# Weight pieces stored as four blocks and read in runs of 4 KB a partition instead of 16 KB

## The chip, the cores and the metric

The kernel runs on the eight cores of one Trainium2 chip, each with its own instruction streams: TensorE (PE, with its weight loads as PEld), VectorE (DVE), ScalarE (ACT), GpSimd (POOL) and SyncE (SP). 16 DMA engines of a core copy from the chip's main memory into its on-chip memory of 128 partitions; SP issues plain copies on one queue and POOL the row gathers on another. The metric is the device time of one launch in microseconds, that of the slowest core. Cores 0 to 3 are one die, 4 to 7 the other.

## The reference

One step of a two-layer backbone in float32 on 128 context tokens and 256 latent tokens of width 1024. Layer 0 mixes by attention and pooling, layer 1 by a gated width-3 convolution. Six modulation vectors a layer come from `silu(cond) @ mod_w` (1024 x 6144). After every mixer stands an expert mixer, whose rows are picked by product keys for each token (cut to what matters here):

```python
q = (xb @ wq).reshape(PEER_BLOCK, PEER_HEADS, 2, PEER_DK)
s = jnp.einsum("nhpk,pek->nhpe", q, subkeys)
sv, si = lax.top_k(s, PEER_TOPK)
...
idx = i1 * PEER_NKEYS + i2
act = jax.nn.gelu(jnp.einsum("nhed,nd->nhe", U[idx], xb), approximate=False)
return jnp.einsum("nhe,nhed->nd", g * act, V[idx])
```

8 heads by 16 experts make 128 rows of U and of V for each token, which differ from token to token. They have to come from main memory by a gather.

## The kernel before, in words

A core owns 48 of the 384 tokens (and computes two neighbours of them in layer 0). It reads every weight once, by itself. So two streams run into a core:

- **The weight stream.** All weight matrices are cut into pieces of 2 MB, 128 partitions of 4096 numbers each (`PIECE`), 44 of them in the tensor `weights`, and one piece of 1 MB (`kv`) in `w_kv`. The list `STREAM` sets their order, and SP issues them in that order (L371), each as soon as its buffer is free. Buffers are the four of `RINGB`, two more made of the gather buffer `GBUF` while no gather needs it, and `AREA_A`. Names such as `m0.0` are modulation matrices (layer, vector), `gc`, `hh`, `gb` and `c_out` those of layer 1's convolution mixer, and `wq1.0` to `wq1.3` the four quarters of layer 1's query projection. Matmuls consume a piece in `wide_block` (L457), `quarter_block` (L490) and `queries` (L654), and the last of each counts `ring_used` up, which frees the buffer.
- **The gathers.** A gather (L418) brings for 128 pairs of token and expert a row of U and one of V, which lie side by side: 128 rows of 8 KB, 1 MB. There are 50 in layer 0 and 48 in layer 1, over six buffers. POOL issues one when the item six before it is used up (`v_used`, L736). Each item goes through a dot product on DVE (L1200), three small ACT steps (L911 to L913) and four matmuls (L736). The first gather of a layer waits for the picked indices (L1145), which come at the end of a chain of projections (L654), key scores (L675) and top-k steps.

Between the two gather stages lies layer 1's mixer: PE works through `m1.2`, `gc`, `hh`, `gb`, `m1.4`, `c_out` and `m1.3`, then `wq1.0`, each of which needs the output of the one before or of layer 0. During layer 0's gathers PE also consumes `m1.0`, `m1.1`, `m0.5` and half of `m1.2` at fixed items (`BESIDE`). `hh` is the first piece that waits for the gather stage to give buffers back: for `AREA_A` after the item `AREA_ITEM` (L367), and for the parts of `GBUF` after the last items that use them (L369).

In memory a piece is one array of 128 by 4096 numbers, a partition's 16 KB in one run.

Of the kernel before, what the change touches and what calls it, by code (L numbers as in the profile page):

```python
# [24 lines left out]
P = 128  # L25
D = 1024
HALF = D // 2
KC = D // P
KH = KC // 2
# [41 lines left out]
PIECE0, DONE, BLOCK_BANK, BLOCK_USE = {}, {}, {}, {}  # L71
# [33 lines left out]
def spare_rows(b):  # L105

    at = GATHERS - HELD * (RING + SPARE - b)
    return range(at, at + HELD)


def last_item(b):

    return max(i for i in range(LAST0 + 1 - GATHERS, LAST0 + 1) if i % GATHERS in spare_rows(b))
# [10 lines left out]
def _buffers():  # L124


    last = {b: -1 - b for b in range(AREA + 1)}
    buffer, before = [], []
    leaving = [AREA] + sorted(range(RING, AREA), key=last_item)
    for n in range(PIECES):  # L130
        if n in PLACED:
            b = PLACED[n]
        elif n == OF_RING:
            b = min(range(RING), key=last.get)
        elif n >= REFILL and leaving:
            b = leaving.pop(0)
        else:
            spare = n < PIECE0["m1.0"] or REFILL <= n < PIECE0["wq1.1"]
            area = REFILL <= n < PIECE0["wq1.0"]
            b = min((x for x in last if x < RING or (area if x == AREA else spare)), key=last.get)  # L140
        buffer.append(b)
        before.append(last[b])
        last[b] = n
    return buffer, before


BUFFER, BEFORE = _buffers()
# [53 lines left out]
def build_step(nc, x_all, x_own, weights, w_kv, w_pool, subkeys, cache_k, cache_v, par, small, qk_gain, table,  # L201
               peer_uv, y_own, k_own, v_own):
    ctx = ExitStack()
    with ctx:
# [5 lines left out]
        def sem(name):  # L210
            if name not in sems:
                sems[name] = ctx.enter_context(nc.semaphore(name))
            return sems[name]
# [96 lines left out]
        ring_in = [sem(f"ring_in{i}") for i in range(AREA + 1)]  # L310
# [5 lines left out]
        def piece_buffer(n):  # L316
            b = BUFFER[n]
            if b < RING:
                return RINGB[:, b, :]
            if b == AREA:  # L320
                return AREA_A[:, :]
            at = spare_rows(b).start
            return GBUF[:, at:at + HELD, :].rearrange("p a b -> p (a b)")
# [31 lines left out]
        @block.sync  # L355
        def _(sp):
            for t in range(TILES):
                sp.dma_start(XA[:, t, :], x_all[t * P:t * P + P, :]).then_inc(x_in[t], 16)
            for n in range(PIECES):
                if n == PIECE0["kv"]:  # L360
                    sp.dma_start(TAB[:, TABLE_EARLY:], table[:, TABLE_EARLY:]).then_inc(sem("table_rest"), 16)
                if BEFORE[n] >= 0:
                    sp.wait_ge(ring_used, BEFORE[n] + 1)
                if n == IN_AREA:
                    sp.wait_ge(sem("probs_turned"), KB)
                if n >= REFILL and BUFFER[n] == AREA:
                    sp.wait_ge(sem("dots_made"), AREA_ITEM + 1)  # L367
                elif n >= REFILL and BUFFER[n] >= RING:
                    sp.wait_ge(sem("v_used"), last_item(BUFFER[n]) + 1)  # L369
                dst, src = piece_buffer(n), w_kv if n == PIECE0["kv"] else weights[n - (n > PIECE0["kv"]), :, :]  # L370
                sp.dma_start(dst[:, 0:src.shape[1]], src).then_inc(ring_in[BUFFER[n]], 16)  # L371
                if n == PIECE0["pool"]:

                    for dst, src in ((QKG[:, :, :], qk_gain), (KT[:, NALL:KEYS], cache_k), (VS[:, KB - 1, :], cache_v),
                                     (WPOOL[:, :, :], w_pool), (X[:, :], x_own), (SKT[:, :, :], subkeys)):
                        sp.dma_start(dst, src).then_inc(sem("operands_in"), 16)
            sp.wait_ge(sem("y_made"), 1)
            sp.dma_start(y_own, H[:, :]).then_inc(sem("out_done"), 16)
            sp.wait_ge(sem("out_done"), 16 * 3)
# [368 lines left out]
        def _(act):  # L748
# [89 lines left out]
            for l in range(LAYERS):  # L838
# [60 lines left out]
                for i in mine:  # L899
                    _, j, h, g = ITEMS[i]  # L900
                    at, s = i - mine[0], i % GATHERS
                    if at == FOURTH_AT:
                        queries(3)
                        turn_queries(3)
                        key_scores(3)
                    act.wait_ge(sem("dots_made"), i + 1)
                    if g == FULL:
                        band, gate = NEAR_BAND, NEAR_RES[:, j // 2, 1:2]
                    else:
                        band, gate = BAND[:, ROWS - GROUP * (g + 1):2 * ROWS - GROUP * (g + 1)], GATE[:, j, h, g:g + 1]  # L910
                    own.do(A.activation(GEL[:, s:s + 1], DOT[:, s:s + 1], ACT.Gelu))  # L911
                    own.do(A.activation(GEL[:, s:s + 1], GEL[:, s:s + 1], ACT.Copy, scale=gate))  # L912
                    A.activation(WM[:, s, :], band, ACT.Copy, scale=GEL[:, s:s + 1]).then_inc(sem("weights_made"), 1)  # L913
                    if at in ROWS_AT and ROWS_AT[at] < GROUPS - l:
                        token_rows(ROWS_AT[at])
                    for j in range(2, PARTS):
                        if at == PICKS_AT[j - 1][2]:
                            gates(j)
                    if at in TAKE_AT[l] and TAKE_AT[l][at][3] != str(SCALE1):
                        take_modulation(TAKE_AT[l][at])  # L920
# [6 lines left out]
        def _(dve):  # L927
# [103 lines left out]
            for x, turned, _, sine in turns:  # L1031
                x, turned, sine = (v.rearrange("p s (a b c) -> p s a b c", a=2, b=2) for v in (x, turned, sine))
                for b in range(2):
                    own.mark(V.tensor_tensor(turned[:, :, :, b, :], x[:, :, :, 1 - b, :], sine[:, :, :, b, :], ALU.mult))
            own.wait()
            for x, _, cosine, _ in turns:
                own.mark(V.tensor_tensor(x, x, cosine, ALU.mult))
# [321 lines left out]
```

## Time and profile before

| what | value |
|---|---|
| runs | 629.38, 630.24 and 637.14 us; median 630.24 us |
| profiled execution, slowest core (5) | span 628.6 us from first to last instruction |
| the eight cores of that execution | spans 618.8 to 628.6 us |
| busy share of that span | PE 69%, DVE 40%, ACT 26%, POOL 17% |
| bytes moved | 200.43 MB, mean 319 GB/s |

The page has no device time of the profiled execution apart from its span; the median of the runs is 1.6 us above the span. In the strips of the page each digit or number stands for a fortieth of the span (15.7 us). A "packet" in the tables of DMA queues is one copied run, or one of the small writes that signal its end: a gather has 128 rows and 16 such writes, as has a weight piece. Queue q0 carries POOL's gathers, q1 what SP issues, q10 what ACT issues.

### The profile page before, as it was taken

Reading aid. Unit: us, or ns where it says so; the run is one execution under the profiler, and the core shown is the slowest. Engines: PE = TensorE matmul, PEld = TensorE weight load, DVE = VectorE, ACT = ScalarE, POOL = GpSimd, SP = SyncE. Lnnn points to the kernel's source line nnn. Section 1 sums busy time; section 2 is a strip of 40 time slices with the busy share of each in tenths; the row PEclk is TensorE's granted clock in tenths of the full one; section 3 lists DMA queues with packets and bytes.
Section 4 is the critical chain, followed back from the end, with each engine's and each line's share of the span. In section 5 each row is a group of like instructions: output and inputs, shape, how many; then the busy total and the mean of one; then the engine's idle time right before and its main releaser. Section 6 shows DMA issues by size and latency. Waiting matters only on the chain.

```text
span 628.6 us, 5096 instructions; the slowest of 8 cores (618.8 to 628.6 us)
## 1 busy us (share of the span) xinstructions
PE 433.7 (69%) x1753; PEld 143.7 (23%) x1753; DVE 251.8 (40%) x750; ACT 163.2 (26%) x435; POOL 109.1 (17%) x116
## 2 busy tenths in 40 slices
PE   0979989786685566384466838998746848666664
PEld 0427443343131011021001103233321302110000
DVE  0320441254742445372343112212565556674334
ACT  4111241132431321230222113001414332422223
POOL 0012000003222223132133000000032332433210
PEclk9988768786686777577555679998976857956556
DMA  8999999999999999999999999999969899999992
GB/s 240 337 328 332 335 331 340 340 328 320 324 330 336 327 339 337 328 322 331 336 331 334 326 339 335 322 344 327 317 194 320 303 308 336 338 344 336 330 343 85
DMA packets 22668, 200.43 MB, mean 319 GB/s; under 512 B 2666, under 2 KB 3274, under 8 KB 4338
## 3 DMA queue, kind: packets, MB, share of 16 engines
q0 software_dynamic: 14112, 102.77, 49.9%
q1 hardware_dynamic: 8064, 97.06, 45.3%
q10 hardware_dynamic: 466, 0.27, 0.3%
q8 instruction: 14, 0.23, 0.1%
q14 instruction: 12, 0.10, 0.0%
HBM read 199.78 MB, written 0.31 MB: 318 GB/s over the span
## 4 chain that ended last, share of the span: by engine, by line
DMA 44%; PE 33%; issue 8%; DVE 7%; ACT 5%; POOL 1%; SPq 1%; DVEq 0%; POOLq 0%; ACTq 0%
DMA GBUF<-peer_uv,IDX 37%; PE PS L457 12%; PE PS L736 7%; DMA RINGB<-weights 5%; DVE GBUF L1200 3%; DMA GBUF<-peer_uv,NEAR_IDX 2%; PE PS L654 2%; PE PS L547 2%; PE PS L433 2%; PE PS L490 1%; PE PS L565 1%; POOL GBUF L418 1%; PE PS L684 1%; ACT AREA_D L913 1%; ACT GEL L912 1%
## 5 line engine op out<-in xcount | busy, mean ns | idle before, releaser
L736 PE MATMUL PS<-GBUF,AREA_D 128*64 128x512 f32 x392 | 158.8, 915 | 133.7 <-ACT AREA_D L913 128.7
L418 POOL DMA_INDIRECT GBUF<-peer_uv,IDX x96 | 100.3, 1045 | 435.1 <-PE PS L736 217.9
L1200 DVE CUSTOM_DVE_ANT_0 GBUF<-GBUF,AREA_A 128x1024 f32<-128x1024 f32 x64 | 78.0, 1224 | 86.2 <-DMA GBUF<-peer_uv,IDX 86.1
L736 PEld LDWEIGHTS PS<-GBUF,AREA_D 128*64 128x64 f32 x392 | 27.6, 182 | 248.5 <-ACT AREA_D L913 224.4
L911 ACT ACTIVATE GEL<-DOT 128x1 f32<-128x1 f32 x98 | 19.7, 201 | 236.7 <-DVE DOT L1200 236.3
L457 PE MATMUL PS<-RINGB,CONDX 128*64 128x512 f32 x192 | 53.9, 710 | 1.6 <-DMA RINGB<-weights 1.6
L1200 DVE CUSTOM_DVE_ANT_0 GBUF<-GBUF,AREA_B 128x1024 f32<-128x1024 f32 x16 | 19.6, 1225 | 52.6 <-DMA GBUF<-peer_uv,IDX 52.6
L913 ACT ACTIVATE AREA_D<-TAB,GEL 128x64 f32<-128x64 f32 x98 | 34.1, 348 | 3.2
L1200 DVE CUSTOM_DVE_ANT_0 GBUF<-GBUF,AREA_C 128x1024 f32<-128x1024 f32 x16 | 19.6, 1226 | 35.7 <-DMA GBUF<-peer_uv,IDX 35.7
L912 ACT ACTIVATE GEL<-GEL,GATE 128x1 f32<-128x1 f32 x96 | 28.3, 294 | 3.1
L457 PEld LDWEIGHTS PS<-RINGB,CONDX 128*64 128x64 f32 x192 | 15.9, 167 | 42.7 <-issue 40.1
L433 PE MATMUL PS<-PAR,TAB 40*64 40x512 f32 x68 | 23.3, 797 | 0.0
L457 PE MATMUL PS<-RINGB,HT 128*64 128x512 f32 x96 | 22.2, 612 | 1.4 <-ACT HT L778 1.4
L654 PE MATMUL PS<-GBUF,HT 128*64 128x256 f32 x128 | 21.4, 508 | 1.4 <-ACT HT L778 1.4
L684 PE MATMUL PS<-H,EXPAND 64*128 64x512 f32 x52 | 18.6, 800 | 5.3 <-ACT AREA_A L877 5.3
L457 PE MATMUL PS<-GBUF,CONDX 128*64 128x512 f32 x80 | 19.4, 635 | 0.0
L654 PE MATMUL PS<-RINGB,HT 128*64 128x256 f32 x128 | 17.0, 425 | 0.0
L527 PE MATMUL PS<-TAB,AREA_A 128*128 128x128 f32 x24 | 4.4, 366 | 17.2 <-DVE AREA_A L988 17.2
L862 ACT ACTIVATE AREA_C<-PS 128x256 f32<-128x256 f32 x8 | 3.1, 383 | 50.5 <-PE PS L654 28.9
L1141 DVE TENSOR_TENSOR AREA_D<-PS,TAB 128x448 f32<-128x448 f32 (+1 forms) x8 | 4.7, 590 | 28.1 <-PE PS L693 28.1
L654 PEld LDWEIGHTS PS<-GBUF,HT 128*64 128x64 f32 x128 | 11.8, 182 | 10.1 <-issue 5.0
L954 DVE COPY ROW<-PS 128x512 f32<-128x512 f32 x4 | 2.8, 688 | 28.1 <-PE PS L457 28.1
(199 smaller groups left out, 433.2 us busy)
## 6 DMA issues: line engine op xcount, KB each, us to landing
RINGB<-weights SPq DMA_DIRECT2D x27, 2048.0 KB, 25.7
GBUF<-weights SPq DMA_DIRECT2D x14, 2048.0 KB, 23.9
AREA_A<-weights SPq DMA_DIRECT2D x3, 2048.0 KB, 17.5
AREA_A<-x_all SPq DMA_DIRECT2D x3, 512.0 KB, 8.3
GBUF<-peer_uv,IDX POOLq DMA_INDIRECT x96, 14.6
RINGB<-w_kv SPq DMA_DIRECT2D x1, 1024.0 KB, 36.4
TAB<-table SPq DMA_DIRECT2D x1, 895.5 KB, 33.6
WPOOL<-w_pool SPq DMA_DIRECT2D x1, 256.0 KB, 34.2
```

The source lines that it names most:

```text
L418: pool.indirect_dma_start(out=GBUF[:, i % GATHERS, :], out_offset=None, in_=peer_uv, in_offset=bass.IndirectOffsetOnAxis(ap=rows, axis=0))\
L433: ins = T.matmul(half_rows(bank, half), pick, PAR[:, :], start=True, stop=stop, tile_position=(0, ROWS * half))
L457: ins = T.matmul(half_rows(bank, half), lhs[:, k, :], piece_buffer(n)[:, at:at + HALF], start=bias is None and k == 0, stop=k == KC - 1, t ...
L490: ins = T.matmul(PS[QROWS * q:QROWS * (q + 1), bank, 0:QW], CONDX[:, k, PICK:ROWS], piece_buffer(n)[:, at:at + QW], start=False, stop=k == ...
L547: ins = T.matmul(PS[:, 4 + t, 0:256], HF[:, k, t * P:t * P + P], piece_buffer(n)[:, at:at + 256], start=k == 0, stop=k == KC - 1)
L654: ins = T.matmul(half_rows(BLOCK_BANK[name], half, slice(0, 2 * P)), HT[:, k, :], piece_buffer(n)[:, at:at + 2 * P], start=k == 0, stop=k ...
L684: ins = T.matmul(PS[:, 3 + half, :], EXPAND[T0:T0 + ROWS, g * P:g * P + P], H[T0:T0 + ROWS, :], start=True, stop=True, tile_position=(T0, 0))
L736: ins = T.matmul(half_rows(ACC_BANK, half), WM[:, i % GATHERS, :], GBUF[:, i % GATHERS, c0:c0 + HALF], start=at == 0, stop=i == mine[-1], ...
L911: own.do(A.activation(GEL[:, s:s + 1], DOT[:, s:s + 1], ACT.Gelu))
L912: own.do(A.activation(GEL[:, s:s + 1], GEL[:, s:s + 1], ACT.Copy, scale=gate))
L913: A.activation(WM[:, s, :], band, ACT.Copy, scale=GEL[:, s:s + 1]).then_inc(sem("weights_made"), 1)
L1200: V.tensor_tensor_reduce(out=rows, in0=rows, in1=XB[g][:, 0, :], scale=1.0, scalar=0.0, op0=ALU.mult, op1=ALU.add, accum_out=DOT[:, i % GA ...
```

## The change

The host cuts each of the 44 pieces of `weights` into four blocks. Block k holds the numbers 1024k to 1024k + 1023 of all 128 partitions, so it is 512 KB in one stretch, 4 KB a partition, and the four runs of a partition lie 512 KB apart. The copy on SP reads the blocks through a rearranged view and writes the same bytes to the same places of the same buffer. `w_kv`, all other loads, the order of the stream, every wait and every count stay as they are.

```diff
-                dst, src = piece_buffer(n), w_kv if n == PIECE0["kv"] else weights[n - (n > PIECE0["kv"]), :, :]
-                sp.dma_start(dst[:, 0:src.shape[1]], src).then_inc(ring_in[BUFFER[n]], 16)
+                if n == PIECE0["kv"]:
+                    dst, src = piece_buffer(n)[:, 0:2 * D], w_kv
+                else:
+                    dst = piece_buffer(n).rearrange("p (k d) -> p k d", d=D)
+                    src = weights[n - (n > PIECE0["kv"]), :, :, :].rearrange("k p d -> p k d")
+                sp.dma_start(dst, src).then_inc(ring_in[BUFFER[n]], 16)
...
-        "weights": np.stack(stream), "w_kv": columns(w_in[:, q_w:q_w + kv_w]),
+        "weights": np.stack([w.reshape(P, KH, D).transpose(1, 0, 2) for w in stream]), "w_kv": columns(w_in[:, q_w:q_w + kv_w]),
```

No instruction is added, taken away or moved on any engine. On SP at the start of the program, the first rows were before:

```order
L358 DMA AREA_A<-x_all 128x1024 x3
L371 DMA GBUF<-weights 128x4096 x3
L371 DMA RINGB<-weights 128x4096
L361 DMA TAB<-table 128x1791
L371 DMA RINGB<-w_kv 128x2048
L371 DMA RINGB<-weights 128x4096 x2
```

and are with the change, on the same engine:

```order
L358 DMA AREA_A<-x_all 128x1024 x3
L375 DMA GBUF<-weights 128x4x1024 x3
L375 DMA RINGB<-weights 128x4x1024
L361 DMA TAB<-table 128x1791
L375 DMA RINGB<-w_kv 128x2048
L375 DMA RINGB<-weights 128x4x1024 x2
```

The copies stand in the same order; only the shape of those from `weights` differs, 4 runs of 1024 numbers in each partition where there was one of 4096.

## Rows read from the trace of the kernel before

**Rows 1.** The page: span, busy time, and the strips of DMA share and rate.
```profile
span 628.6 us, 5096 instructions; the slowest of 8 cores (618.8 to 628.6 us)
PE 433.7 (69%) x1753; PEld 143.7 (23%) x1753; DVE 251.8 (40%) x750; ACT 163.2 (26%) x435; POOL 109.1 (17%) x116
DMA  8999999999999999999999999999969899999992
GB/s 240 337 328 332 335 331 340 340 328 320 324 330 336 327 339 337 328 322 331 336 331 334 326 339 335 322 344 327 317 194 320 303 308 336 338 344 336 330 343 85
```
**Rows 2.** DMA queues (packets, MB, share of 16 engines) in 384 to 430 us: weights alone.
```profile
q1 hardware_dynamic: 1049, 15.24, 99.8%
```
**Rows 3.** DMA queues in 540 to 600 us: gathers alone.
```profile
q0 software_dynamic: 2761, 20.13, 99.3%
```
**Rows 4.** DMA queues in 352 to 360 us: both streams.
```profile
q1 hardware_dynamic: 113, 1.82, 67.0%
q0 software_dynamic: 109, 0.84, 37.1%
```
**Rows 5.** DMA queues in 352 to 372.4 us: the last gathers of layer 0.
```profile
q0 software_dynamic: 166, 1.16, 19.4%
```
**Rows 6.** DMA queues in 3 to 8 us: mostly x_all, runs of 4 KB.
```profile
q1 hardware_dynamic: 289, 1.08, 69.1%
```
**Rows 7.** Windows of core 5: engines' busy us, TensorE clock, DMA share, GB/s at the end.
```profile
280.00:300.00 20.00, 9.20 (x38) 2.28 (x34) 6.34 (x14) 2.54 (x9) 6.83 (x6) 0.75 1.00 325
304.00:344.00 40.00, 24.25 (x50) 3.83 (x52) 16.04 (x26) 11.38 (x40) 12.09 (x13) 0.50 0.99 334
384.00:430.00 46.00, 44.46 (x200) 14.38 (x202) 8.87 (x16) 4.79 (x11) 0.00 (x0) 1.00 1.00 332
452.00:460.00 8.00, 5.36 (x24) 2.36 (x26) 4.43 (x20) 2.66 (x4) 0.83 (x1) 0.84 0.44 165
460.00:464.00 4.00, 2.74 (x22) 1.45 (x18) 3.56 (x25) 0.00 (x0) 2.92 (x5) 0.90 0.46 141
```
**Rows 8.** Chain that ended last (start us, us, what), around the end of layer 0.
```profile
343.74 28.70 DMA GBUF<-peer_uv,IDX
372.44 0.03 issue
...
374.80 2.00 PE PS L736 x4
```
**Rows 9.** Timeline of PE: start us, us, line, operation; three pieces used in layer 1.
```profile
429.93 3.60 PE L457 MATMUL PS<-GBUF,CONDX 128*64 128x512 f32 x16
...
436.37 5.36 PE L654 MATMUL PS<-GBUF,HT 128*64 128x256 f32 x32 [0.69 <-ACT HT L778]
...
443.83 3.67 PE L654 MATMUL PS<-RINGB,HT 128*64 128x256 f32 x32
```
**Rows 10.** Timeline of SP: issues of `hh` (first), `wq1.0` and `m1.5` (last).
```profile
346.48 0.33 SPq L371 DMA_DIRECT2D AREA_A<-weights  x1
404.41 0.33 SPq L371 DMA_DIRECT2D GBUF<-weights  x1
447.54 0.33 SPq L371 DMA_DIRECT2D RINGB<-weights  x1
```
**Rows 11.** DMA issues in 402 to 406 us (`wq1.0`): KB, us to landing.
```profile
GBUF<-weights SPq DMA_DIRECT2D x1, 2048.0 KB, 25.0
```
**Rows 12.** Timeline of POOL: the last gather of layer 0, the first of layer 1.
```profile
343.74 0.94 POOL L418 DMA_INDIRECT GBUF<-peer_uv,IDX  x1 [2.45 <-PE PS L736]
459.17 0.94 POOL L418 DMA_INDIRECT GBUF<-peer_uv,IDX  x1 [114.49 <-DVE IDX L1145]
```
**Rows 13.** Waits of PE for weights, in the whole span: us in total, times, longest.
```profile
PE PS L457 <- DMA RINGB<-weights: 1.6, 1, 1.6
```
**Rows 14.** Chain at the start of the program.
```profile
2.12 1.94 SPq L371
...
6.14 32.29 DMA RINGB<-weights
```

## The prediction

> **What bounds the kernel now.** The page comes first. No engine is busy for more than 69% of the span, while the strip of DMA share reads 9 in all slices but four and the rate lies between 303 and 344 GB/s in all but three [rows 1]. The reader is to see those three: the first slice, the slice of 194 GB/s at about 460 us, and the last. The kernel is bound by what the DMA engines bring, so a change is worth what it does to the rate, or to the time in which these engines have nothing to do.
>
> The DMA queues by stretches show what the rate depends on. Weights alone, in runs of 16 KB, move 332 GB/s: 1049 packets, 15.24 MB, 99.8% of 16 engines for 46 us, or 48.2 engine-us a MB [rows 2, 7]. Gathers alone, in runs of 8 KB at scattered places, take 99.3% of 16 times 60 us for 20.13 MB, or 47.4 engine-us a MB [rows 3]. Twice as many packets a MB cost nothing. Beside each other in 352 to 360 us, the two queues moved 113 and 109 packets, so they take turns one for one, and bytes went 1.82 to 0.84 MB [rows 4]: the stream with the long runs gets two thirds.
>
> The windows, the chain and the timelines show the hole at 460 us. In 452 to 464 us the core moved 8 x 165 + 4 x 141 kB = 1.88 MB, where 12 us at 332 GB/s are 3.98 MB: 2.10 MB, or **6.3 us**, are missing [rows 7]. The weight stream had run out (its last piece was issued at 447.54 us, when PE had used `wq1.1` and so given the buffer back [rows 9, 10]), and the first gather of layer 1 was issued at 459.17, after 114.49 us of waiting for indices [rows 12]. The indices stand at the end of a PE chain that starts with the end of layer 0, and that ends with its last gather, issued at 343.74 and landed 28.70 us later, at 372.44 [rows 8]. PE waited for weights for only 1.6 us in the whole span [rows 13].
>
> **The change part by part.** No instruction is added or moved; the 44 copies of `weights` carry four runs a partition. Three things can change.
>
> *Whose turn it is.* If the queues go on taking turns run by run, a turn of both is now 4 + 8 KB where it was 16 + 8 KB. Beside weights a gather gets two thirds of the rate, not one third, and its rows come in half the time. While both queues are full this only shifts bytes between them: the sum stays, and so does the time of the stage. It matters at the end of layer 0. From 352 us gathers had 1.16 MB left [rows 5] and needed until 372.44 us, 20.4 us, because `hh` and `gb` streamed beside them (`hh` was issued at 346.48, [rows 10]). At half the time for a turn they are through in 10.2 us, at about 362. The same weights then follow, at the same times as before, since the sum of both has not changed.
>
> So PE can start layer 1 10 us earlier, until it runs into its weights. The tightest piece is `wq1.0`: issued at 404.41, it landed 25.0 us later, at 429.4 us, and was used at 436.37 [rows 9 to 11]. It has 7.0 us to spare. The chain behind it then moves by 7.0 us, not by 10: indices at about 452.2 us in place of 459.17, `wq1.1` used at 436.8 in place of 443.83, and the last piece issued at about 440.5 in place of 447.54, so that the stream does not break off early. The first gather is issued while weights still flow, and the hole of 6.3 us closes. The missing bytes were all that it cost; from there on the gathers run at the rate of the DMA engines to the end. Gain 6.3 us. What is late next: PE will wait some us for `wq1.0`, and that costs nothing while DMA is full.
>
> In layer 0 itself, `m1.1` to `gc` land later, since they get a third. Their use is fixed to items, four to five items behind each other, and the page of waits names no wait for them [rows 13]; I cost this at nothing, covered by the four buffers of the ring. If that cover is short, PE stops in the middle of the items.
>
> *What a short run costs.* Nothing by rows 2 and 3, which compare 16 with 8 KB. The nearest row with 4 KB is that of 3 to 8 us, mostly `x_all`: 69.1% of 16 x 5 us for 1.08 MB, or 51.2 engine-us a MB [rows 6], 6% over the 48.2 of weights. It is a stretch in which copies begin, so it is an upper bound. The 44 pieces hold 92.3 MB, at 48.2 / 16 us a MB 278 us of all engines; 6% of it are 17 us. A gain isn't excluded either: runs of neighbouring partitions now lie closer together. The best slice of the strip, 344 GB/s against 332 [rows 1, 7], would be 3.5%, or 10 us. Between -10 and +17 I take +0.5 us, near the two long stretches, which hold 35 MB against the 1 MB of the other.
>
> *Longer company.* Weights beside gathers went at 325 GB/s in 280 to 300 us, gathers alone at 334 in 304 to 344 [rows 7], 2.7% apart. Between 150 and 343 us seven pieces (`m1.1`'s second to `gc`) come in beside gathers, 14.7 MB: at two thirds of 325 GB/s 68 us, at one third 136 us. 68 us more of company at 2.7% are 1.8 us; in 352 to 360 both together moved 2.66 MB, 332 GB/s [rows 4], which says 0. I take 1 us. On SP nothing waits for the issue of a copy.
>
> **Sum.** 628.6 - 6.3 + 0.5 + 1.0 = 623.8 us of span. The median of the runs stood 1.6 us above the profiled span, so I forecast **625.4 us**, 0.8% below the 630.24 of before.
>
> **The rivals.**
>
> *Nothing moves (630).* The turn may not be one run. The counts of rows 4 fit as well with turns of a whole engine's share of a copy: 8 runs of each and the small write behind them. Then the share of weights is 32 runs of 4 KB to 8 of 8 KB, two thirds as before, layer 0 ends at the same time and the hole stays. That gives 628.6 + 1.6 = 630, up to 632 with the small terms. The Trainium skill, "DMA: Bandwidth & Descriptors", section "Queues, rings and completion order", speaks for it: an engine goes round its queues by packets of some 9 to 17 descriptors and does not switch inside one. Against it stands only that nothing in the rows asks for a turn longer than a run. 15%.
>
> *Short runs lose rate (slower).* The four runs of a partition lie 512 KB apart, where 16 KB were read in one stretch. If each run then costs what rows 6 show, the 44 pieces take up to 17 us more, and slower weights eat the room of `wq1.0` as well, so that only part of the hole closes: 625.4 + 17 = 642 at the upper end, 634 for half of it. It decides against me as soon as weights alone move less than 332 x (1 - 6.3 / 278) = 324 GB/s. Against it stand the scattered rows of the gathers, which lose nothing. The Trainium skill (the same page, "Latency and other measured facts") has a measurement that points this way: copies with a row pitch of 512 KiB moved 207 GB/s where 214 were full. By that figure, as an estimate, weights would lose 3.3%, 9 us, and the sum would be 634. 17%.
>
> *Writing the copy down takes too long (slower).* SP was held 1.94 us by the first weight copy of 144 packets [rows 14]. A copy now has 512 + 16 = 528. If preparing them took in proportion, 7.1 us, it would be longer than the 6.3 us in which 2 MB move, and the pieces that stream alone (140 us before the first gather and 85 us in layer 1's mixer, at 6.3 us a piece 35 pieces) would cost 0.8 us each: 28 us, about 653. Against it: a later issue takes 0.33 us [rows 10]. 4%.
>
> *Neighbouring runs gain rate (faster).* Weights at 344 GB/s: 10 us less, and the hole closed, 615. Nothing in the profile shows that 16 KB runs are held back by their length. 10%.
>
> **How the numbers follow.** My own case has 54%, with a range of its own of 620 to 630. The range of 8 in 10 takes in the rival of 630, the lower half of the slower one and most of the faster one: 615 to 636. A measurement of this kernel can tell about 2% from no change, here 617.6 to 642.8 us. Faster by over 2%: most of the last rival, 8%. Slower by over 2%: the slow preparation and the far end of the rate rival, 7%. The rest, 85%, lies within 2%.
>
> **What would show it.** In the queues beside each other: packets still one for one, and q1 at about a third of the bytes; if weights keep two thirds, the first step is wrong. The last gather of layer 0 landing at 360 to 364 us, the first of layer 1 issued at 451 to 454, a new wait of PE for weights of a few us at L654, and no slice of the strip under 300 GB/s around 460 us. Weights alone in a stretch of layer 1's mixer at 330 to 334 GB/s; under 324 the sum turns. The first wait for weights ended at 6.14 + 32.29 = 38.4 us [rows 14]; by the upper bound of 6% it would end 2 us later, and if preparation binds, 3 us or more. What would make the forecast wrong: a lower rate of 4 KB runs, or a hole that only moves to another place, as PE waits longer for `wq1.0` than the 3 us that I allow for.

## The result: a little slower, and the profile after

Before, 21 runs between 626.28 and 641.08 us; with the change 21 runs between 632.45 and 643.03 us. Ratio 1.0085, 95% interval 1.0063 to 1.0107. (The medians, 637.14 and 634.78 us, stand the other way round only because more runs of before fell into the slower state of a whole die; the ratio compares undisturbed runs.) The forecast was 0.8% faster. The change is 0.85% slower on these runs; two later comparisons, on two chips, gave 0.9992 and 1.0036 (below).

The page of the changed kernel, slowest core 3, with the rows that answer to [rows 1]:

```profile
span 631.3 us, 5096 instructions; the slowest of 8 cores (621.1 to 631.3 us)
DMA  7999999999999999999999999999999899999991
GB/s 231 312 336 303 317 318 328 325 322 330 321 332 325 328 329 318 311 346 322 337 323 327 336 328 329 327 333 336 325 309 321 297 301 321 342 329 346 331 370 80
q0 software_dynamic: 14112, 102.77, 48.6%
q1 hardware_dynamic: 24960, 97.06, 47.2%
```

The slice that held 194 GB/s holds 309: the hole is gone. What is new are the slices two to nine, which fell from 328 to 340 GB/s to 303 to 336. Before, the same two queues read:

```profile
q0 software_dynamic: 14112, 102.77, 49.9%
q1 hardware_dynamic: 8064, 97.06, 45.3%
```

Shares times spans give the account for these two cores. The SP queue was busy for 0.453 x 628.6 = 284.8 us before and 0.472 x 631.3 = 298.0 us after, 13.2 us more for the same 97.06 MB. The gathers' queue went from 313.7 to 306.8 us, 6.9 us less. While both queues are full their packets' times overlap, so how the extra time divides between the two is rough; their sum is firmer. Together the DMA engines are busy 6.3 us longer and idle 3.6 us less, and 6.3 - 3.6 is the 2.7 us of span.

Windows of core 3, which answer to [rows 7] (the last columns are granted clock, DMA share and GB/s):

```profile
20.00:145.00 125.00, 99.21 (x628) 48.93 (x628) 33.90 (x110) 28.58 (x58) 6.72 (x14) 0.90 1.00 319
384.00:430.00 46.00, 44.52 (x196) 14.13 (x192) 8.53 (x16) 3.43 (x8) 0.00 (x0) 0.97 0.99 332
452.00:460.00 8.00, 5.13 (x22) 1.72 (x20) 3.06 (x11) 4.67 (x6) 0.00 (x0) 0.81 1.00 322
```

and core 5 of before in the first of these windows:

```profile
20.00:145.00 125.00, 110.61 (x628) 52.52 (x626) 33.64 (x109) 29.19 (x59) 6.72 (x14) 0.78 1.00 334
```

The DMA share is 1.00 in both, so the engines had work all the time and were slower at it: 319 against 334 GB/s in the first stage, where weights stream alone. In 384 to 430 us, also weights alone, these two cores differ by nothing, and the mean of the eight cores by 1.2% (335.0 and 331.0). In the first stage the eight cores' mean fell from 334.5 to 320.9, 4.1%.

The queues in 260 to 268 us, with both streams full, answer to [rows 4]:

```profile
q0 software_dynamic: 209, 1.51, 59.0%
q1 hardware_dynamic: 214, 0.81, 38.7%
```

Packets go in equal numbers as before, and the weights' part of the bytes is 0.81 of 2.32 MB, 35% where it was 68%. What PE of core 3 waited for weights:

```profile
PE PS L461 <- DMA RINGB<-weights: 3.8, 1, 3.8
PE PS L494 <- DMA AREA_A<-weights: 3.3, 1, 3.3
PE PS L494 <- DMA RINGB<-weights: 2.3, 1, 2.3
PE PS L461 <- DMA GBUF<-weights: 2.0, 1, 2.0
```

Three of the four waits lie before the first gather: in the first stage slower weights hold PE up. They are not to be set against the single 1.6 us of [rows 13]: that is core 5, and core 3 of the kernel before waited 5.4 us for weights, others up to 7.2. On the mean of the eight cores PE waited 4.4 us before and 11.1 us with the change. The first gather of layer 1 (POOL's timeline, against [rows 12]) and the issue of `hh` (SP's timeline, against [rows 10]):

```profile
461.70 0.94 POOL L422 DMA_INDIRECT GBUF<-peer_uv,IDX  x1 [107.19 <-DVE IDX L1149]
```

```profile
356.80 0.37 SPq L375 DMA_DIRECT2D AREA_A<-weights  x1
```

The first gather did not come earlier (459.17 before); the hole closed because weights still flow when it starts. `hh` was issued 10 us later, since the item that it waits for was reached later. So was the last gather of layer 0, here in the chain of the changed kernel (against [rows 8]):

```profile
353.49 17.60 DMA GBUF<-peer_uv,IDX
```

It was issued 9.75 us later and took 11.1 us less to land, so it landed at 371.09 us in place of 372.44. On the mean of the eight cores the last gather was issued at 341.7 us before and at 351.3 us with the change. Up to that issue SP's queue had brought 63.24 MB on core 5 before and on core 3 with the change, and all queues together ran at 328 GB/s before and at 320 with the change. Most of the delay arises in the first stage: by 145 us SP's queue of core 3 had brought 44.66 MB where that of core 5 before had brought 46.65, and 2.0 MB are 6 us. That is where the 10 us of the faster gathers went. What the turns did change is which bytes come late. When the last gather landed, SP's queue had brought 69.32 MB before and 65.98 MB with the change, and the 3.3 MB of weights put off by this are 10 us of transfers, enough to fill the hole.

### The profile page after: what moved, and what is told of

Same layout as the page of the kernel before. It is cut to its first block, busy times and chain, and to the rows that moved or that the text cites. A ratio compares the mean times of both kernels' runs of the same rounds, so it can differ in the third digit from the quotient of the medians.

```text
span 631.3 us, 5096 instructions; the slowest of 8 cores (621.1 to 631.3 us)
## 1 busy us (share of the span) xinstructions
PE 432.2 (68%) x1753; PEld 140.3 (22%) x1753; DVE 252.5 (40%) x750; ACT 163.3 (26%) x435; POOL 112.6 (18%) x116
## 3 DMA queue, kind: packets, MB, share of 16 engines
q1 hardware_dynamic: 24960, 97.06, 47.2%
## 4 chain that ended last, share of the span: by engine, by line
DMA 51%; PE 24%; DVE 8%; issue 7%; ACT 6%; SPq 1%; POOL 1%; DVEq 0%; POOLq 0%; ACTq 0%
DMA GBUF<-peer_uv,IDX 30%; PE PS L461 8%; DMA GBUF<-peer_uv,NEAR_IDX 7%; PE PS L740 6%; DMA RINGB<-weights 5%; DMA GBUF<-weights 5%; DMA AREA_A<-weights 4%; DVE GBUF L1204 3%; PE PS L658 2%; PE PS L551 2%; POOL GBUF L422 1%; PE PS L437 1%; SPq L375 1%; ACT AREA_D L917 1%; ACT GEL L916 1%
## 5 line engine op out<-in xcount | busy, mean ns | idle before, releaser
L740 PE MATMUL PS<-GBUF,AREA_D 128*64 128x512 f32 x392 | 163.8, 941 | 132.8 <-ACT AREA_D L917 130.9
L422 POOL DMA_INDIRECT GBUF<-peer_uv,IDX x96 | 103.1, 1074 | 438.0 <-PE PS L740 233.4
L461 PE MATMUL PS<-RINGB,CONDX 128*64 128x512 f32 x192 | 58.0, 758 | 3.8 <-DMA RINGB<-weights 3.8
L461 PE MATMUL PS<-GBUF,CONDX 128*64 128x512 f32 x80 | 18.0, 597 | 2.0 <-DMA GBUF<-weights 2.0
L658 PE MATMUL PS<-GBUF,HT 128*64 128x256 f32 x128 | 17.2, 429 | 1.4 <-ACT HT L782 1.4
L984 DVE TENSOR_TENSOR AREA_D<-PS,M 128x512 f32<-128x512 f32 x4 | 2.8, 692 | 25.5 <-PE PS L461 19.4
```

The costliest lines, as they stand in the source:

```text
L422: pool.indirect_dma_start(out=GBUF[:, i % GATHERS, :], out_offset=None, in_=peer_uv, in_offset=bass.IndirectOffsetOnAxis(ap=rows, axis=0))\
L461: ins = T.matmul(half_rows(bank, half), lhs[:, k, :], piece_buffer(n)[:, at:at + HALF], start=bias is None and k == 0, stop=k == KC - 1, t ...
L658: ins = T.matmul(half_rows(BLOCK_BANK[name], half, slice(0, 2 * P)), HT[:, k, :], piece_buffer(n)[:, at:at + 2 * P], start=k == 0, stop=k ...
L740: ins = T.matmul(half_rows(ACC_BANK, half), WM[:, i % GATHERS, :], GBUF[:, i % GATHERS, c0:c0 + HALF], start=at == 0, stop=i == mine[-1], ...
```

## The experiments

The theory after the result: the change does three things at once. Turns by runs close the hole (gain). A 4 KB run costs the DMA engines more time a byte wherever it lies (loss). And the 512 KB between a partition's four runs cost more on top (loss). The rival to the second was that only the place counts; the rival to all three, that the loss comes from the turns themselves. The main readings are rates of weights alone, as means over the eight cores' windows, and ratios of the time to that of the kernel before on the same chip.

All variants share a function that decides for each piece how many runs a partition has and where they lie; the lines that matter are shown, and `...` marks what is left out.

### Run length without the distance: `near4`

```diff
+        # a partition's runs one behind the other, GAP numbers apart, so that they stay separate runs
+        width = PIECE // runs
+        dst = dst.rearrange("p (k d) -> p k d", d=width)
+        return dst, src[0:P * runs * (width + GAP)].rearrange("(p k d) -> p k d", p=P, k=runs)[:, :, 0:width]
```

with `GAP` = 64 numbers, 256 bytes, and four runs for every piece. The gaps also move the partitions apart, from 16 to 17 KB.

> All 44 pieces in four runs of 4 KB a partition, as in the change, but a partition's four runs lie one behind the other in memory (256 bytes apart), so that only the length of the run differs from before, not the place. Run-cost theory (each run costs the DMA engine a fixed time wherever it lies): weights alone in 20 to 145 us move 321 GB/s as with the change (before: 334), the total is that of the change, ratio to before 1.005 to 1.011. Place theory (the four runs 512 KB apart are what costs): 333 to 335 GB/s in 20 to 145 us, the hole at 460 us closed, ratio 0.988 to 0.994.

Measured: ratio 0.9996 (0.9959 to 1.0034). 330.1 GB/s in 20 to 145 us, 332.9 in 384 to 430. That is neither theory alone. Run length does cost: 2.2% of the first stage against the 337.5 and 337.4 GB/s that 16 KB moved in later traces (`before2`, `late4`). That the distance costs as well, the pairs with padding below show. The windows' answer for one core:

```profile
20.00:145.00 125.00, 111.52 (x626) 52.71 (x624) 33.41 (x109) 29.01 (x58) 6.72 (x14) 0.78 1.00 330
```

### Another distance: `pad4`, and again as `pad4b`

```diff
+    src = src.rearrange("(k q) -> k q", k=runs)[:, 0:P * width].rearrange("k (p d) -> p k d", d=width) if PAD else \
+        src.rearrange("(k p d) -> p k d", k=runs, p=P)
...
+            w = np.concatenate([w.reshape(runs, -1), np.zeros((runs, PAD), np.float32)], axis=1)
```

with `PAD` = 1024 numbers, 4 KB.

> The change with 4 KB of padding behind each block, so that a partition's four runs lie 516 KB apart instead of 512 KB. Run-cost theory: nothing differs from the change, 321 GB/s in 20 to 145 us, ratio to before 1.005 to 1.011. Place theory: the power of two is broken, rate 326 GB/s or more in 20 to 145 us, ratio under 1.003.

Measured: ratio 0.9962 (0.9923 to 1.0001), 331.5 GB/s in 20 to 145 us and 333.4 in 384 to 430. As the place theory had it, though 16 KB still move more (337.4 GB/s in the first stage of `late4` on the same chip).

### The first stage alone, and the rest alone: `early4` and `late4`

```diff
+    return (4, False) if n < PIECE0["m1.1"] else (1, False)     # early4
+    return (4, False) if n >= REFILL else (1, False)            # late4
```

> Runs of 4 KB, 512 KB apart, for the pieces of the first stage alone (m0.0 to m1.0, 20 of 44), runs of 16 KB from m1.1 on, so the turns beside the gathers are those of before. If the loss sits in the first stage and the gain in the turns: first gather 3 to 4 us later than before on the mean of the cores, hole at 460 us open as before (5 to 7 us of idle DMA), ratio 1.005 to 1.009. If the loss comes from the turns beside gathers instead: ratio 0.998 to 1.003.

> The other half: runs of 16 KB up to gc, runs of 4 KB, 512 KB apart, for hh and all pieces behind it (18 of 44). If the turns close the hole: first stage as before (334 GB/s), last gather of layer 0 lands 7 to 10 us earlier, idle DMA around 460 us under 2 us, ratio 0.989 to 0.995. If the loss comes from the turns or lies evenly in all pieces: ratio 0.998 to 1.006.

Measured on one chip: `early4` 1.0028 (0.9982 to 1.0075), `late4` **0.9929** (0.9901 to 0.9958). The split is clear at its good end: the whole gain sits in the late pieces. These are 16 of 44, not 18 as the expectation says, and the 8 pieces from `m1.1` to `gc` are in 16 KB in both kernels. For `early4` the interval holds both expectations; its trace has the hole open and the first stage slow. Its first gather, which was to come 3 to 4 us later, is no measure of this: it came at 146.2 us on the mean of the cores, 147.0 in `late4`, whose first stage is that of before. The last gather of layer 0 is: issued at 340.9 us in `early4` and 337.5 in `late4`. The strips of rate of `early4`, then of `late4`:

```profile
GB/s 223 323 338 317 321 326 333 330 331 339 337 330 338 334 345 291 310 338 344 342 344 339 335 346 346 338 342 347 241 178 311 328 345 337 342 341 330 344 338 117
```

```profile
GB/s 248 340 331 339 346 339 344 322 345 288 306 347 325 344 344 343 334 319 359 333 336 338 331 324 329 333 327 332 328 333 343 327 329 315 319 343 342 338 364 55
```

The reader is to see the two slices of 241 and 178 GB/s, which have no partner in the second strip. First stage: 327.0 against 337.4 GB/s on the mean of the cores. In 384 to 430 us it is the other way round, 342.4 (16 KB) against 332.8 (4 KB). The time between issue and landing of layer 0's last gather shows the turns. In the chain of `early4`:

```profile
344.23 27.81 DMA GBUF<-peer_uv,IDX
```

and of `late4`:

```profile
339.00 17.69 DMA GBUF<-peer_uv,IDX
```

10.1 us less, where the prediction had 10.2. That they agree to 0.1 us is luck: the prediction counted from 352 us on only, and in the recorded pair the difference is 11.1 us (28.70 and 17.60).

### The kernels again, on one chip: `before2` and `change2`

> The kernel before once more, for its trace on the chip of its neighbours here: weights alone in 20 to 145 us at 334 to 338 GB/s on the mean of the cores, 2.5 to 9 us of idle DMA around 460 us, ratio to before 0.997 to 1.003 by every theory.

> The change once more, on the same chip as its neighbours here. If run length alone costs: 20 to 145 us at the rate that the near layout showed (330 GB/s, 2% under 16 KB). If the place costs too: 321 to 327 GB/s there, 3 to 4% under 16 KB. Ratio to before 1.000 to 1.010 either way, since one chip has shown 1.0085.

Measured: `before2` 0.9980 (0.9932 to 1.0028). `change2` 0.9992 (0.9957 to 1.0026), so no slower and no faster on this chip. First stage 337.5 against 326.5 GB/s, 3.3% apart; 384 to 430 us 340.4 against 332.6, 2.3% apart; in 440 to 470 us, where the hole lies, 238.4 against 316.5 GB/s, 7 us of transfers. On this chip the hole of before was wider than in the recorded traces (there 271.6 against 326.5 GB/s in 440 to 470 us, 5 us), and the first stage lost less. Both point the way of the better ratio; one trace each doesn't show that they account for it.

### Shorter runs: `near2k`

> All pieces in eight runs of 2 KB a partition that lie one behind the other. Run-cost theory: each run costs a fixed time, so seven further runs a partition cost 7/3 of what three did: 20 to 145 us at 319 to 322 GB/s where 4 KB moved 330 and 16 KB 337, total ratio 1.015 to 1.03 against 0.9996 of the near 4 KB. Place theory (length costs nothing): 329 GB/s or more there, ratio under 1.003. Weights beside gathers should get 2 of 10 KB a turn, 20% of the bytes.

Measured: ratio 1.0170 (1.0109 to 1.0231), 316.5 GB/s in the first stage and 317.1 in 384 to 430 us, lower than expected. DMA queues in 384 to 430 us of `near4` and `near2k`:

```profile
q1 hardware_dynamic: 3846, 15.28, 99.9%
```

```profile
q1 hardware_dynamic: 7252, 14.63, 101.9%
```

736 us of engines times the share, over the bytes: 48.1 and 51.3 engine-us a MB. With runs of 16 KB `early4` moved 15.78 MB in that window at 100.1%, 46.7 a MB. So 4 KB cost 3% and 2 KB 10% over 16 KB: more than 7/3 times as much, and a fixed time for each run isn't the whole of it. Beside gathers, in 260 to 268 us of `near2k`:

```profile
q0 software_dynamic: 292, 2.13, 76.5%
q1 hardware_dynamic: 291, 0.58, 24.2%
```

Equal numbers again, and 21% of the bytes, where 20% were expected.

### Two runs of 8 KB: `far8`

```diff
+    return 2, False
```

> All pieces as two blocks, two runs of 8 KB a partition, 1 MB apart. Run-cost theory: a third of the near 4 KB loss, 20 to 145 us at 334 to 336 GB/s; weights and gathers share a turn 8 to 8 KB, so the last gather of layer 0 lands earlier than before by half of what 4 KB gave, and the hole is half closed or more: ratio 0.992 to 0.998. Place theory (a power of two between runs costs): under 331 GB/s in 20 to 145 us, ratio 1.000 to 1.008.

Measured: ratio **0.9923** (0.9882 to 0.9965). 335.5 GB/s in the first stage, 341.1 in 384 to 430 us, where 16 KB on the same chip gave 337.5 and 340.4. Runs of 8 KB cost 0.6% in the one and nothing in the other, and their turns, 8 to 8 KB (126 packets of weights and 124 of gathers in 346 to 352 us), are enough to close the hole: 329.8 GB/s in 440 to 470 us against 238.4.

### Change and padded layout side by side: `change3` and `pad4b`

> The change a third time, beside the padded layout on one chip. Ratio to before 0.998 to 1.010; weights alone in 20 to 145 us 3 to 4% under the 16 KB rate, in 384 to 430 us 1 to 2.5% under it.

> Blocks 516 KB apart once more, on the same chip as the change. If the 512 KB between a partition's runs cost something in the first stage: 20 to 145 us 1.3 to 2.5% faster than the change there, no difference in 384 to 430 us, total 0.3 to 0.8% below the change. If the place never mattered and only chips differed: both rates and both totals within 0.3% of the change.

Measured on one chip: `change3` 1.0036 (0.9996 to 1.0077), `pad4b` 0.9974 (0.9930 to 1.0017). First stage 326.5 against 330.6 GB/s, 1.3%; 384 to 430 us 332.8 against 333.1. The intervals of the two ratios overlap, the rates of the first stage do not. Cores 0 and 1 in 20 to 145 us, first of the change, then padded:

```profile
20.00:145.00 125.00, 101.56 (x643) 49.66 (x644) 36.06 (x122) 29.22 (x58) 7.96 (x16) 0.89 1.00 328
...
20.00:145.00 125.00, 100.64 (x645) 51.21 (x646) 35.87 (x117) 29.78 (x59) 7.06 (x15) 0.91 0.99 324
```

```profile
20.00:145.00 125.00, 102.70 (x658) 51.02 (x656) 37.52 (x130) 29.16 (x58) 8.87 (x17) 0.89 1.00 331
...
20.00:145.00 125.00, 101.92 (x646) 52.08 (x646) 36.09 (x114) 30.20 (x60) 6.73 (x14) 0.91 1.00 331
```

With the change one core of each pair (0 and 1, 2 and 3, and so on) has 324 or 325 GB/s and the other 328 or 329. With 4 KB more between the blocks all eight have 330 or 331. The Trainium skill, "DMA: Bandwidth & Descriptors", section "Latency and other measured facts", reports lower rates for copies whose rows, one for each partition, lie a large power of two apart, and full rate again with 4 KB of padding. Here it is the runs of one partition that lie so, and this pair of kernels agrees in kind, at 1.3%.

### Only the pieces that stream beside the last gathers: `tail4` and `tail2k`

```diff
+    return (4, False) if PIECE0["hh"] <= n < PIECE0["m1.4"] else (1, False)    # tail4; tail2k has (8, True)
```

> Runs of 4 KB for hh and gb alone, 4 of 44 pieces, the ones that stream beside the last gathers of layer 0; 16 KB for all others. By the theory that turns close the hole and run length costs rate: the last gather of layer 0 lands 7 to 10 us earlier than before, idle DMA around 460 us under 2.5 us, weights alone in 384 to 430 us at 337 to 341 GB/s, ratio 0.986 to 0.993. If late pieces in 4 KB were needed too (the wait for wq1.0): idle DMA still over 3 us, ratio 0.994 or more.

> Runs of 2 KB for hh and gb alone, so that gathers get 8 of 10 KB a turn. Last gather of layer 0 another 1 to 3 us earlier than with 4 KB, but the chain behind it already meets its weights, and four pieces in 2 KB cost 10% more engine time while they are alone: ratio within 0.3% of the 4 KB one, 0.986 to 0.995.

Measured: `tail4` 0.9930 (0.9886 to 0.9974), `tail2k` **0.9896** (0.9844 to 0.9948). Both beat the kernel before; their intervals overlap each other and those of `late4` and `far8`. The trace of `tail2k` has 337.4 GB/s in the first stage, 339.5 in 384 to 430 us, 334.4 in 440 to 470, and its last gather of layer 0 needed 16.25 us to land, 1.4 us less than in `late4`. Four pieces of 44 are enough for the gain.

### Why only in the first stage: `change4`, `rev4`, `pad256b`

```diff
-                    dst, src = piece_buffer(n), weights[n - (n > PIECE0["kv"]), :]
+                    dst, src = piece_buffer(n), weights[PIECES - 2 - n + (n > PIECE0["kv"]), :]
...
-        "weights": in_memory(stream), "w_kv": columns(w_in[:, q_w:q_w + kv_w]),
+        "weights": in_memory(stream)[::-1], "w_kv": columns(w_in[:, q_w:q_w + kv_w]),
```

is `rev4`; `pad256b` is `pad4` with `PAD` = 64.

> The change as the reference of its two neighbours on one chip: weights alone in 20 to 145 us at 326 to 327 GB/s (mean of the cores; 321 on the chip of the recorded trace), in 384 to 430 us at 332 to 333.

> The change with its 44 pieces in the opposite order in memory, so that the first stage reads the last 40 MB of the tensor. If the first stage is slow because of where its pieces lie: 20 to 145 us at 330 GB/s or more, 384 to 430 us under 331. If it is the stage (all cores starting together and streaming alone), not the place in the tensor: 20 to 145 us within 1 GB/s of the change, 384 to 430 us too.

> Blocks 512 KB and 256 bytes apart. If leaving the power of two by any amount were enough: 20 to 145 us at 330 to 331 GB/s as with 4 KB of padding. If a shift of at least a run's length is needed: 326 to 327 GB/s, as with the change.

One trace each on one chip. In 20 to 145 us: 327.4, 329.4 and 330.6 GB/s; in 384 to 430 us: 336.0, 334.0 and 334.6. The profiled runs took 622.49, 625.08 and 622.40 us, and the one run of the kernel before beside them 629.49; single runs give no ratio. Padding of 256 bytes moved what 4 KB of it had moved in `pad4b` (330.6 GB/s). The opposite order falls between the two expectations: some of the loss may follow the place in the tensor, but 2 GB/s in one trace do not settle it. Why the distance costs in the first stage and not in the later one stays open. That all cores start together and read the same offsets at the same time in the first stage would fit, and so would the uneven pairs; it wasn't tried.

## Why the prediction was wrong, point by point

- **Bound by DMA, and where the hole is: held.** Every kernel that closed the hole without losing much rate in the first stage (`late4`, `far8`, `tail4`, `tail2k`) was faster by 0.7 to 1.0%.
- **The turns: held.** Packets in equal numbers beside gathers of 8 KB, with weights in runs of 2, 4, 8 or 16 KB, and the weights' part fell from 68% to 35%. The rival in which an engine's share of a whole copy is the turn is out: it would give four runs of weights for one of a gather. The Trainium skill's rule for it (the same page, "Queues, rings and completion order": a whole packet, typically 9 to 17 descriptors, before the engine goes on to the next queue) was cited for that rival. Groups of 17 runs of weights to the 9 descriptors of a gather's share would show as unequal counts, and the counts are equal. Whether a turn is one run, or a group with as many runs on either queue, they do not tell; for the shares it makes no difference.
- **Layer 0's end 10 us earlier, and the hole closed: half held.** The last gather's time to landing shrank by 10.1 us between `early4` and `late4`. In the changed kernel itself that gather was issued 9.75 us later and landed at 371.09 us, not at the forecast 360 to 364, so the earlier end was spent on the way there, and the first gather of layer 1 stood at 461.70 in place of the forecast 452.2. The hole closed all the same, 165 to 322 GB/s in 452 to 460 us, with weights that the turns had put off.
- **What a short run costs: this is the step that failed.** "Between -10 and +17 I take +0.5 us" was the term; the SP queue took 13.2 us more for the same bytes, of which 6.3 us were left after the gathers' queue had taken 6.9 us less; and layer 0's last gather was issued 9.6 us later on the mean of the cores. The argument from rows 2 and 3 compared 16 with 8 KB, and there it is right: `far8` lost 0.6% or nothing. It does not carry on to 4 KB, where weights alone lose 2 to 3%, nor to 2 KB with some 6 to 10%. The 51.2 engine-us a MB of [rows 6], the only row with runs of 4 KB, was much nearer than the two long stretches, which held no run of 4 KB: the changed kernel's SP queue went from 46.9 to 49.1 engine-us a MB, 4.6%, where that row had said 6%.
- **The distance between runs: priced as a rival, not in the sum.** It has cost 1.3% of the first stage on two chips (`change3` against `pad4b`, and `early4` against `pad4`, 327.0 against 331.5 GB/s). The rival "short runs lose rate" is the one that came true. Its condition was that weights alone move less than 324 GB/s; the first stage moved 320.9 and the later one 331.0. Its sum, 634 for half of the bound, is near the runs, whose median is 634.8 us. Part of that is luck: it had the hole only partly closed, and the hole closed while the first stage lost more. And the sign that the prediction named, 330 to 334 GB/s in layer 1's mixer, came true (332 on core 3) while the loss stood in the first stage, for which it named no rate.
- **Longer company: small.** Core 3's 325 GB/s in 240 to 300 us with the change is the same 325 that core 5 had with both streams before [rows 7]; the loss of this stage on the mean of the cores (156 to 340 us, 331.2 to 328.2 GB/s) was under 1%, or 1.7 us against the 1 us taken.
- **Waits.** The forecast wait for `wq1.0` did not come on core 3; its waits are in the first stage and one piece earlier than `wq1.0`, 11.4 us in all.
- **Writing the copy down, as a rival: not seen.** The first weight copy held SP for 1.63 us, not 7.1. Later copies held it for longer than before (a median of 5.5 us for those into `RINGB`, 0.33 before), but the DMA share was 1.00 in 20 to 145 us all the while.
- **Neighbouring runs gain rate, as a rival: out.** Weights alone moved 320.9 and 331.0 GB/s on the mean of the cores, less than before in both stretches.
- **The size of the total.** On the recorded runs the losses outweigh the gain by 0.85%; in the two later comparisons the total was 0.9992 and 1.0036. What makes the first stage lose 4.1% in the recorded pair and 3.3% between `before2` and `change2` wasn't found.

## What to carry to other kernels

In this kernel, where two queues feed the same DMA engines, the length of a run is a priority: shorten the runs of the stream that can wait, and only for the pieces that meet the urgent stream. Do not shorten them below 8 KB anywhere else. Four runs of 4 KB that lie 512 KB apart cost another 1.3% where weights stream alone at the start, and 256 bytes of padding were enough against it; two runs of 8 KB lay 1 MB apart and lost 0.6% or nothing, so not every power of two costs as much. A cost that two long runs do not show can still be there for short ones: take it from the row with the same run length, even if that row is small.

## What the runs showed of the hardware that I had not expected

| weights alone, runs of | 20 to 145 us | 384 to 430 us |
|---|---|---|
| 16 KB (`before2`, `late4` / `early4`) | 337.5, 337.4 | 340.4, 342.4 |
| 8 KB, 1 MB apart (`far8`) | 335.5 | 341.1 |
| 4 KB, one behind the other (`near4`) | 330.1 | 332.9 |
| 4 KB, 516 KB apart (`pad4`, `pad4b`) | 331.5, 330.6 | 333.4, 333.1 |
| 4 KB, 512 KB apart (`change2`, `change3`, `change4`) | 326.5, 326.5, 327.4 | 332.6, 332.8, 336.0 |
| 2 KB, one behind the other (`near2k`) | 316.5 | 317.1 |

GB/s a core, mean of eight cores with all of them streaming, from traces of four chips. The recorded pair stands lower: 334.5 and 335.0 with 16 KB, 320.9 and 331.0 with the change. The cost of run length is not even: nothing to speak of from 16 to 8 KB, then 2 to 3% to 4 KB, then another 4 to 5% to 2 KB. The eight cores, which follow the same program, also lie closer together in some traces with the hole closed: spans of 612.9 to 624.9 us in `before2`, 615.6 to 618.1 in `pad4`. That closing the hole does this isn't shown: the changed kernel of the recorded pair closed it too, and its cores spread over 10.2 us (621.1 to 631.3). Since the slowest core counts, a smaller spread would be part of a gain.
